# Decoder block on eight cores: the residual summed in PSUM, the last expert row added by VectorE, and a shorter final root

**Trace summary.** The page is one execution under the profiler, slowest core; times in us unless marked ns, Lnnn a source line. Parts: engine busy times, 40 slices in busy tenths (PEclk is TensorE's granted clock), DMA queues, the critical chain, the costliest instruction groups (busy, mean ns, idle before and its releaser), DMA issues.

```text
span 686.1 us, 6443 instructions; the slowest of 8 cores (680.8 to 686.1 us)
## 1 busy us (share of the span) xinstructions
PE 529.8 (77%) x2018; PEld 271.8 (40%) x2018; DVE 461.7 (67%) x1175; ACT 158.7 (23%) x367; POOL 189.6 (28%) x188
## 2 busy tenths in 40 slices
PE   0999999999898998876975775675766767648775
PEld 0455486454456438852422222222322223213322
DVE  4978866799896996549477476477386486395344
ACT  3673740200040201241112012022021021021112
POOL 0034300000573001423532432432432333324300
PEclk9999999999996999998998997997898898997898
DMA  8995407724899867999999999999999999999992
GB/s 215 283 296 189 150 1 192 238 85 162 247 296 279 315 175 268 305 332 332 341 332 340 331 331 335 333 334 335 341 335 338 333 332 342 337 336 332 329 343 116
DMA packets 34738, 191.90 MB, mean 280 GB/s; under 512 B 3984, under 2 KB 4240, under 8 KB 17424
## 3 DMA queue, kind: packets, MB, share of 16 engines
q0 software_dynamic: 18432, 134.23, 58.0%
q1 hardware_dynamic: 15696, 56.52, 26.9%
q10 hardware_dynamic: 576, 0.74, 0.5%
HBM read 190.95 MB, written 0.52 MB: 279 GB/s over the span
## 4 chain that ended last, share of the span: by engine, by line
PE 32%; DMA 30%; DVE 23%; issue 8%; POOL 3%; ACT 2%; POOLq 0%; ACTq 0%; DVEq 0%; SPq 0%
DMA rows<-in_experts,idx 26%; PE main L920 9%; PE main L881 5%; PE main L883 5%; PE main L882 5%; PE main L1105 4%; DVE junk L1566 3%; DMA more_stage<-in_weights 2%; DVE wf L1199 2%; POOL ws L648 1%; DMA pos<-in_pos 1%; DVE w L1194 1%; DVE match L1552 1%; DMA wf<-in_weights 1%; DVE match L1553 1%
## 5 line engine op out<-in xcount | busy, mean ns | idle before, releaser
L920 PE MATMUL main<-rows,diag 128*128 128x512 f32 x512 | 265.5, 680 | 115.5 <-ACT diag L700 115.5
L1566 DVE CUSTOM_DVE_ANT_0 junk<-rows,x_expert 128x1024 f32<-128x1024 f32 x128 | 154.2, 1225 | 127.5 <-DMA rows<-in_experts,idx 127.2
L920 PEld LDWEIGHTS main<-rows,diag 128*128 128x128 f32 x512 | 109.5, 219 | 270.9 <-ACT diag L700 138.9
L672 POOL DMA_INDIRECT rows<-in_experts,idx x128 | 137.8, 1077 | 252.6 <-PE main L920 204.2
L881 PE MATMUL main<-w,x_turned 128*128 128x512 bf16 (+1 forms) x192 | 68.0, 354 | 19.9 <-DVE w L1194 17.0
L1199 DVE TENSOR_TENSOR wf<-wf 128x1024 bf16<-128x1024 f32 x48 | 62.2, 1362 | 8.9 <-DMA wf<-in_weights 8.3
L882 PE MATMUL main<-w,x_turned 128*128 128x512 bf16 (+1 forms) x192 | 67.8, 353 | 0.0
L883 PE MATMUL main<-w,x_turned 128*128 128x512 bf16 (+1 forms) x192 | 67.8, 353 | 0.0
L855 ACT ACTIVATE gel<-hid 128x4 f32<-128x4 f32 (+2 forms) x37 | 7.6, 205 | 250.4 <-DVE hid L1566 250.4
L700 ACT ACTIVATE diag<-con,fac 128x128 f32<-128x128 f32 x128 | 41.4, 390 | 8.5 <-DVE fac L1157 8.2
L644 POOL TENSOR_TENSOR scan_tmp<-ws,etab 128x512 f32<-128x512 f32 x2 | 6.1, 3043 | 103.3 <-DVE ws L1397 103.3
(11 more groups left out here) (329 smaller groups left out, 615.6 us busy)
## 6 DMA issues: line engine op xcount, KB each, us to landing
wf<-in_weights SPq DMA_DIRECT2D x48, 512.0 KB, 11.2
wf<-in_weights SPq DMA_DIRECT2D x4, 2048.0 KB, 10.1
stage<-in_weights SPq DMA_DIRECT2D x20, 256.0 KB, 11.0
x_turned<-in_x_turned SPq DMA_DIRECT2D x8, 512.0 KB, 9.7
x_rows<-in_x_rows SPq DMA_DIRECT2D x8, 512.0 KB, 12.9
more_stage<-in_weights SPq DMA_DIRECT2D x12, 256.0 KB, 11.2
rows<-in_experts,idx POOLq DMA_INDIRECT x128, 22.4
mem_rows<-in_mem_rows SPq DMA_DIRECT2D x1, 1024.0 KB, 14.3
```

What stands on the lines that cost most here:

```text
L672: pool.indirect_dma_start(buf[n % NBUF][:, :], None, ins["experts"], bass.IndirectOffsetOnAxis(idx[:, n:n + 1], 0)).then_inc(got[n % NBUF] ...
L920: mm = pe.matmul(sum_ps[j][:, :], diag[:, n % 8, :], buf[n % NBUF][:, D + j * HALF:D + (j + 1) * HALF], start=n == 0, stop=n == SLOTS - 1)
L1566: dve.tensor_tensor_reduce(junk[:, n % 2, :], buf[n % NBUF][:, 0:D], xe[:, :], 1.0, 0.0, ALU.mult, ALU.add, hid[:, n:n + 1]).then_inc(dott ...
```

**Starting point.**

| | before |
|---|---|
| median of 3 runs | 683.73 us (681.99 to 685.07) |
| the profiled execution: its slowest core, which is the span | 686.1 us |
| spans of the eight cores in it | 680.8 to 686.1 us |
| TensorE busy | 529.8 us (77%) |
| VectorE busy | 461.7 us (67%) |
| ScalarE busy | 158.7 us (23%) |
| GpSimd busy | 189.6 us (28%) |
| expert rows gathered | 134.23 MB in 128 transfers, 58.0% of the DMA engines' span |
| chain that ended last: gathers of expert rows | 26% of the span |
| products of the slots (L920) | 512 of 680 ns mean, idle 115.5 us before them |
| dot products (L1566) | 128 of 1225 ns mean, idle 127.2 us on gathers |

**Computes.**

```python
def _rms_norm(x, gain):
    return x * lax.rsqrt(jnp.mean(x * x, axis=-1, keepdims=True) + EPS) * gain

def _peer(xn, w_q, keys, u_exp, v_exp):
    ...                                              # idx, w: 128 experts of a token and their weights
    ug = jnp.take(u_exp, ib, axis=0)                 # (tokens, 8, 16, 1024)
    vg = jnp.take(v_exp, ib, axis=0)
    hid = jnp.einsum("td,thkd->thk", xb, ug)
    act = jax.nn.gelu(hid) * wb
    return jnp.einsum("thk,thkd->td", act, vg)
    ...
h = h + _peer(_rms_norm(h, norm_ffn), ...)
return _rms_norm(h, norm_final)
```

**Modification.** The residual `h` goes into the two PSUM banks at the start of the slots, as a product of the identity with each half of `h`. The products of slot 127 and its diagonal are dropped: VectorE multiplies its `v` row by its factor and adds the PSUM sum in one instruction per half, once slot 126 has been added. ScalarE's square carries the factor 1/sqrt(D), one VectorE step adds both partial sums and epsilon, and GpSimd does only the power. VectorE's half of `y` is made from `h`, the root and the gain in one instruction.

```diff
@@ -43,6 +43,7 @@
 PH, PK, NK = 8, 16, 128
 HC = 2 * PH
 SLOTS = PH * PK
+LAST = SLOTS - 1
 Q0, K0, V0, G0, U0, GATE0 = 0, 512, 1024, 1536, 2048, 2560
 GAMMA = [1.0 - 2.0 ** (-5.0 - h) for h in range(RH)]
 NEG = -3.0e38
@@ -460,8 +461,8 @@
     mer_done, hsq_done, hrs_done = sem("mer_done"), sem("hsq_done"), sem("hrs_done")
     best_ready, exp_done, idx_ready = sem("best_ready"), sem("exp_done"), sem("idx_ready")
     dotted, gelued, fac_ready, diag_ready, added = sem("dotted"), sem("gelued"), sem("fac_ready"), sem("diag_ready"), sem("added")
-    half_added, sum_read, ysq_done, yrs_done = sem("half_added"), sem("sum_read"), sem("ysq_done"), sem("yrs_done")
-    y_gained, y_ready = sem("y_gained"), [sem(f"y_ready{j}") for j in range(2)]
+    sum_read, ysq_done, yrs_done = sem("sum_read"), sem("ysq_done"), sem("yrs_done")
+    y_gained, yms_ready, y_ready = sem("y_gained"), sem("yms_ready"), [sem(f"y_ready{j}") for j in range(2)]
     dchain, pchain, achain = sem("dve_step"), sem("pool_step"), sem("act_step")
 
     def col(name, i=None):
@@ -672,9 +673,8 @@
                     pool.indirect_dma_start(buf[n % NBUF][:, :], None, ins["experts"],
                                             bass.IndirectOffsetOnAxis(idx[:, n:n + 1], 0)).then_inc(got[n % NBUF], 16)
             elif k == "final":
-                pool.wait_ge(ysq_done, 2)
-                link(pool.tensor_tensor(one(Y_SS), one(Y_SS), one(Y_SS1), ALU.add))
-                root(one(Y_RS), one(Y_SS), D).then_inc(yrs_done, 1)
+                pool.wait_ge(yms_ready, 1)
+                pool.tensor_tensor(one(Y_RS), one(Y_SS), one(MINUS_HALF), ALU.pow).then_inc(yrs_done, 1)
 
 
     @block.scalar
@@ -694,7 +694,7 @@
         def diagonals(group):
             first, count = GROUPS[group]
             act.wait_ge(fac_ready, group + 1)
-            for n in range(first, first + count):
+            for n in range(first, min(first + count, LAST)):
                 if n >= 8:
                     act.wait_ge(added, n - 7)
                 act.activation(diag[:, n % 8, :], col("ident"), ACT.Copy, scale=fac[:, n:n + 1]).then_inc(diag_ready, 1)
@@ -858,10 +858,10 @@
                 for j in range(2):
                     cols = slice(j * HALF, (j + 1) * HALF)
                     act.wait_ge(sum_read, j + 1)
-                    act.activation(junk[:, 0, cols], h[:, cols], ACT.Square, accum_out=one((Y_SS, Y_SS1)[j])).then_inc(ysq_done, 1)
+                    act.activation(junk[:, 0, cols], h[:, cols], ACT.Square, scale=D ** -0.5, accum_out=one((Y_SS, Y_SS1)[j])).then_inc(ysq_done, 1)
 
                 act.wait_ge(yrs_done, 1)
-                act.wait_ge(y_gained, 2)
+                act.wait_ge(y_gained, 1)
                 act.activation(y[:, HALF:], y[:, HALF:], ACT.Copy, scale=one(Y_RS)).then_inc(y_ready[1], 1)
 
 
@@ -911,16 +911,17 @@
         def weigh(group):
 
             for n in range(GROUPS[group][0], sum(GROUPS[group])):
+                if n == LAST:
+                    break
+                if n == 0:
+                    for j in range(2):
+                        read_out(pe, LAST_IN_BANK[2 + j])
+                        pe.matmul(sum_ps[j][:, :], ident, h[:, j * HALF:(j + 1) * HALF], start=True, stop=False)
                 pe.wait_ge(diag_ready, n + 1)
                 pe.wait_ge(got[n % NBUF], 16 * (n // NBUF + 1))
-                if n == 0:
-                    for j in (2, 3):
-                        read_out(pe, LAST_IN_BANK[j])
                 for j in range(2):
                     mm = pe.matmul(sum_ps[j][:, :], diag[:, n % 8, :], buf[n % NBUF][:, D + j * HALF:D + (j + 1) * HALF],
-                                   start=n == 0, stop=n == SLOTS - 1)
-                    if n == SLOTS - 1 and j == 0:
-                        mm.then_inc(half_added, 1)
+                                   start=False, stop=n == LAST - 1)
                 mm.then_inc(added, 1)
 
         pe.wait_ge(con_in, 16)
@@ -1570,17 +1571,16 @@
                 for j in range(2):
                     cols = slice(j * HALF, (j + 1) * HALF)
                     if j == 0:
-                        dve.wait_ge(half_added, 1)
-                    else:
-                        dve.wait_ge(added, SLOTS)
-                    tt(h[:, cols], h[:, cols], sum_ps[j][:, :], ALU.add).then_inc(sum_read, 1)
-                for j in range(2):
-                    cols = slice(j * HALF, (j + 1) * HALF)
-                    dve.wait_ge(sum_read, j + 1)
-                    tt(y[:, cols], h[:, cols], g_fin[:, cols], ALU.mult).then_inc(y_gained, 1)
+                        dve.wait_ge(added, LAST)
+                        dve.wait_ge(fac_ready, len(GROUPS))
+                    stt(h[:, cols], buf[LAST % NBUF][:, D + j * HALF:D + (j + 1) * HALF], fac[:, LAST:LAST + 1], sum_ps[j][:, :],
+                        ALU.mult, ALU.add).then_inc(sum_read, 1)
+                dve.wait_ge(sum_read, 2)
+                tt(y[:, HALF:], h[:, HALF:], g_fin[:, HALF:], ALU.mult).then_inc(y_gained, 1)
+                dve.wait_ge(ysq_done, 2)
+                stt(one(Y_SS), one(Y_SS), EPS, one(Y_SS1), ALU.add, ALU.add).then_inc(yms_ready, 1)
                 dve.wait_ge(yrs_done, 1)
-                dve.wait_ge(y_gained, 1)
-                ts(y[:, 0:HALF], y[:, 0:HALF], one(Y_RS), None, ALU.mult).then_inc(y_ready[0], 1)
+                stt(y[:, 0:HALF], h[:, 0:HALF], one(Y_RS), g_fin[:, 0:HALF], ALU.mult, ALU.mult).then_inc(y_ready[0], 1)
     ctx.close()
 
 
```

**Forecast.** The prediction took the wait for gathered expert rows to bound the kernel from 301 us. Scaling 2.25 us earlier, less 0.2 for the first store, early products at zero, gave 683.73 - 2.05 = 681.7 us, range 679.7 to 683.9.

**After the run.** The edit hardly moved the run time (-0.34%).

| | before | after |
|---|---|---|
| median of 20 runs each, on the same chips | 684.13 us | 682.31 us |
| ratio, 95% interval | | 0.9966 (0.9953 to 0.9978) |
| the profiled execution: slowest span | 686.1 us | 680.5 us (its time 682.35 us) |

The gain is 0.34% of 684.13, 2.3 us (1.5 to 3.2). A few disturbed runs on either side (up to 709.6 us) are left out of the ratio but not out of the medians. The two profiled spans lie 5.6 us apart, more than that, so a part of their difference is not the change's.

The account below looks back on a forecast made before the run.

Parts of the forecast that it names:

- a gain of 2.05 us behind the last factor: End of the kernel: scaling starts 2.25 us earlier, less 0.2 us delay of the first store, net 2.05 us.
- The prediction had 2.25: End chain: the scaling starts at about 680.2 us instead of 682.44, 2.25 us earlier.
- two fused additions of 0.69 us each: End chain on VectorE: from about 677.13 us, two fused steps of about 0.69 us end at 678.55.
- the first store's delay: After the root: VectorE's half of the scaling grows from 0.49 to about 0.69 us, delaying the first store by 0.2.
- about 1.9 us of the 2.77 us: Start of the slots: two identity products fit into about 1.9 us of TensorE's 2.77 us idle time; charged zero.
- three products in 2.92 us: Start of the slots: three TensorE products lasted 2.92 us, given with the estimate of about 1.9 us for the pair.
- the gathers set its pace: Slot stage: from 301 us the core waits for gathered expert rows; the change does nothing to that pace.
- The forecast's danger, a stage 1% slower: Slot stage of 375 us: shifted gather issue makes it 1%, 3.7 us, slower, giving 685.5 us; no separate chance given.
- slot 126's products to be done when the last factor is: End chain: slot 126's products end at 677.09 us, the last factor is ready at 677.04, so VectorE starts about 677.13.

**Why the prediction was right.**

**The forecast.** It said 681.7 us, a gain of 2.05 us behind the last factor, nothing elsewhere, and most likely a change of under 0.5%. Measured were 682.31 us and a ratio of 0.9966 (0.9953 to 0.9978), a gain of 2.3 us (1.5 to 3.2).

**The main cause: slot 127 left TensorE.** Before, its factor (gelu times weight) went through a diagonal and two products, and the second addition of the residual ended 3.20 us behind the factor. Now VectorE multiplies the row by the factor, adds the PSUM sum, and is through 1.52 us behind the factor. With this part alone (the old root put back) the time from the start of the last dot product to the start of the scaling, the tail, fell from 7.07 to 5.39 us on seven of eight cores, 1.68 us, at a time of 681.66 us.

**The second part: the root.** With the shorter root alone the tail was 6.48 or 6.49 us on every core, 0.58 less, at 683.56 us and a ratio of 0.9993. The parts add up: 1.68 + 0.58 = 2.26, and the changed kernel has 4.82 us, 2.25 less, on six of eight cores. The prediction had 2.25. Averaged over the eight cores of each run, the recorded spans follow the traces: 678.4 us for the kernel before, 676.6 with slot 127 on VectorE alone (1.8 less, interval 1.1 to 2.4), 677.8 with the shorter root alone (0.6 less, interval 0 to 1.2).

**Where the sum hit by luck.** The forecast let two fused additions of 0.69 us each begin at 677.13 and end at 678.55, though that sum is 678.51. The steps took 0.74 us each, but the second starts about 0.08 us before the first ends, and the pair took 1.41 us. The longer step, the overlap and the spare 0.04 us cancel.

**What was given back, under-sized.** VectorE's half of the scaling became one fused step with two tensors. The forecast charged 0.2 us for the first store's delay; the step took 0.75 us and not 0.69, against 0.49 of the one-tensor step before, and from the scaling's start to the end it became 3.92 instead of 3.67 us. From the start of the last dot product to the end it was 10.74 us before, and 8.75 on the six cores where TensorE was on time. So the net gain of such a core is 1.99 us, not 2.05. By the Trainium skill, page "VectorE: DVE Perf Modes", section "Mode 2×_2P", a float32 operation with one tensor in SBUF can use both read ports and one with two tensors cannot. The trace agrees in direction: 0.49 against 0.69 to 0.75 us, a ratio of 1.4 to 1.5 and not 2 for 512 columns.

**The products with the identity cost nothing where they were put.** The forecast gave them about 1.9 us of the 2.77 us for which TensorE stood idle. They took 1.88 us while ScalarE loaded the gelu's table, and TensorE still waited 1.05 us. As the only change they gave a ratio of 1.000 (0.9964 to 1.0035). The 1.9 us had a wrong reading behind them: "three products in 2.92 us" are three matmul records, and a float32 product is two records. At that pace the pair, four records, would have taken 3.9 us and not fitted. The pace of that row was that of a low clock, 0.52 in those three microseconds; the early products ran at 1.00 and fitted. They do bring something at the other end: with the residual added by VectorE behind the factor instead, the tail was 6.13 us and not 4.82.

**A shorter slot stage was not the cause.** The two profiles tempt to it: from the first gather to the last dot product the mean was 407.1 us before and 404.0 after. But the kernel with only the shorter root, whose slots are issued as before, had 403.8, and the one without the early products 404.4. The shorter stage is thus there without any part of the change that touches the slots. The DMA engines were busy for 0.97 or 0.98 of it on every core of all six kernels, so the gathers set its pace, as forecast, and the higher clock at its start did not shorten it by more than the 0.4 us between 404.4 and 404.0. The long stage belongs to one execution: its cores had a mean span of 683.3 us, and in 31 others of the same kernel this mean was at most 680.5. What made it longer there, the runs don't show. The forecast's danger, a stage 1% slower, did not come.

**A step that failed: TensorE being on time.** The forecast took slot 126's products to be done when the last factor is. That held on six cores, to 0.06 us. On cores 3 and 4 of the changed kernel they ended 0.95 and 1.09 us behind the factor, and there the gain in the tail was 1.38 and 1.24 us. Core 3 was the slowest core of that execution, the one that sets the time. The changed kernel's core 3 by stretches (us, busy time of the engines, then the granted clock):

```profile
core 3: us, PE busy (x) PEld busy (x) DVE busy (x) ACT busy (x) POOL busy (x), PEclk, DMA share, GB/s
...
660.00:663.00 3.00, 0.99 (x1) 0.50 (x2) 1.67 (x4) 0.90 (x3) 0.00 (x0) 0.60 1.00 347
663.00:667.30 4.30, 4.30 (x7) 1.69 (x6) 2.21 (x5) 0.65 (x3) 0.00 (x0) 0.50 0.98 339
667.30:673.60 6.30, 6.24 (x15) 2.54 (x13) 2.96 (x8) 1.36 (x5) 0.00 (x0) 0.99 0.16 69
```

TensorE stood idle for two thirds of 660 to 663, and the granted clock fell to 0.50, the 1.2 GHz level, until 667.3. Seven matmuls filled 4.30 us there, fifteen filled 6.24 at 0.99, and the backlog lasted to the end. On core 4, behind 1.97 us of idle time, the clock fell from 1.00 to 0.50 under the products of slot 126 themselves, which took 3.06 us instead of 1.98. The Trainium skill, page "TensorE: Matmul & The Clock Gate", Part 1, says that the throttled state is the default and that activity releases it. The trace of core 3 agrees, since the clock fell in an idle stretch and rose again under dense work.

Such dips are older than the change: in the kernel before, core 4 had the clock at 0.50 from 9 to 6 us ahead of its last dot product, and TensorE had caught up in time. Being late without slot 127's move is possible too: with the early products alone, one core of eight was late by 0.98 us. What the move takes away is a cushion: before, the products of slot 127 began 0.43 us behind those of slot 126 (677.52 - 677.09), and a delay up to that stayed hidden. One suspicion stays open. Four cores were late by 0.3 us or more in the traces: these two, the one with the early products alone, and one with only the old root put back. All four belong to the 24 core executions with the early products, and none to the 24 without; that is too few to tell chance from cause, and no run was made to part them.

**How far the times go.** The time of the slowest core bears only the sum: the intervals of the single parts reach 1. What each part is worth comes from the traces of all eight cores, and the mean core spans agree with them.

**What to carry to other kernels.**

In a sum that streams through TensorE, the last term can be cheaper on the engine that reads the sum out anyway: one fused multiply and add replaced a diagonal, two products and a plain addition, and took 1.68 us off the end. The term before it must then be done in time, since nothing behind it hides a late TensorE any more. Put what is known early (the residual) into the accumulator while TensorE waits, and price it by the idle time at that place. Judge a 2 us change by rows that start at a common event on every core; the slot stage of two executions differed by 3 us where nothing in it was changed.

**What was not expected of the hardware.**

Wherever TensorE was on time, the tail repeats to 0.02 us over the cores of a kernel (7.07 us before, 6.49 with the shorter root, 6.13 without the early products, 5.39 with the old root, 4.82 changed), while the slot stage, with the same slots in the same order, had a mean of 407.1 us in one execution and of 403.8 in another. Two fused steps of 744 ns each stand in 1.41 us of time, so the second starts before the row of the first has ended: the price of a pair back to back is less than twice the single row.

Two products in idle time kept the clock up. Behind 2.77 us of idle time the granted clock was 0.50 to 0.53 in the first three microseconds of the slots' products, on all eight cores of the kernel before; of the 24 core executions traced without the early products 21 fell below 0.99 there. With 1.88 us of early products and 1.05 us of idle time in that place it was 1.00 on all 24. Here it bought no time, since the gathers set the pace.
